# Moving five value pages and x's rows ahead of the decode stretch, and part of w_out within it

## The diff under test

The ring of value pages begins at slot 6, so that the first five pages lie where the second-last weights of the projection have already been used, and the last projection's weights move behind them. The five pages are issued once 50 of the 54 blocks are filled (`blk_filled`), the others as before. The loads of x's rows for the residual go ahead of the next key pages: the first tile before the last key page of batch 0, the others behind that batch's memory keys. The first HGRN unit of w_out goes ahead of batch 1's first four key pages, and the gate that releases it comes after two key transposes in place of four. In the last batch, both prompt tiles of the other w_out rows come behind `decode_values`; before, one stood in pieces within the batch.

```diff
--- before.py
+++ after.py
@@ -196,7 +196,10 @@
         vring = [view(WORK + s * FW, FW) for s in range(VRING)]
 
         def vpage(b, g):
-            return vring[(NPG * b + g) % VRING]
+            return vring[(NPG * b + g + 6) % VRING]
+
+        V_EARLY = 5
+        w_last = view(WORK + 8704, KC, P)
 
         vnew = view(TOK + 8 * FW, FW)
         qk_new = view(RAW, 16, NS)
@@ -649,7 +652,7 @@
                     sp.dma_start(decay_b[HB * a:HB * (a + 1), t, 0:PAST // 4].rearrange("p (g k) -> p g k", k=32), old[:, a]).then_inc(x_again, 16)
                     sp.dma_start(decay_b[HB * a:HB * (a + 1), t, PAST // 4:], decay[HB * t:HB * (t + 1), PAST:KEYS]).then_inc(x_again, 16)
             sp.wait_ge(blk_filled, 50)
-            sp.dma_start(wslot[0][:, :, 0:P], w_in_d[:, :, gt0 + 5 * P:gt0 + 6 * P]).then_inc(w_in_slot[0], 16)
+            sp.dma_start(w_last, w_in_d[:, :, gt0 + 5 * P:gt0 + 6 * P]).then_inc(w_in_slot[0], 16)
             def load_wo_hgrn(n):
                 sp.dma_start(wo_hgrn[n % 2], w_out_d[:, 6:12, n * 512:(n + 1) * 512]).then_inc(wo_in[n % 2], 16)
 
@@ -661,21 +664,25 @@
                 if g == 4:
                     sp.wait_ge(hn_done, NN)
                 load_key_page(0, g, True)
+            def load_tokens(t, n):
+                sp.dma_start(h_tok[0:n, t, :], x_tok_d[t]).then_inc(x_again, 16)
+
+            assert no == N_ROWS_OUT
+            sp.wait_ge(out_done, 16 * no)
+            sp.wait_ge(x_again, DECAY_IN)
+            load_tokens(0, P)
             sp.wait_ge(pa_out, NU)
             load_key_page(0, K_EARLY, True)
             load_mem_keys(0, True)
-            assert no == N_ROWS_OUT
-            sp.wait_ge(out_done, 16 * no)
-            sp.wait_ge(x_again, DECAY_IN)
+            load_tokens(1, P)
+            load_tokens(2, NS)
+            sp.wait_ge(gate_done, 2)
+            load_wo_hgrn(0)
             for g in range(4):
                 load_key_page(1, g)
-            sp.wait_ge(gate_done, 2)
-            load_wo_hgrn(0)
             load_mem_keys(1)
             for g in range(4, NPG):
                 load_key_page(1, g)
-            for t, (t0, n) in enumerate(TILES):
-                sp.dma_start(h_tok[0:n, t, :], x_tok_d[t]).then_inc(x_again, 16)
             load_wo_hgrn(1)
             for b in range(2, NB):
                 for g in range(NPG):
@@ -878,13 +885,15 @@
 
 
             pool.wait_ge(ptrow_in, 16)
-            pool.wait_ge(blk_filled, NFILL)
-            pool.wait_ge(mk_loaded, 16)
+            pool.wait_ge(blk_filled, 50)
 
             def load_values(b, g):
                 used = NPG * b + g - VRING
                 if used >= 0 and (g == 0 or used % NPG == 0):
                     pool.wait_ge(d_pv, used // NPG + 1)
+                if (b, g) == (0, V_EARLY):
+                    pool.wait_ge(blk_filled, NFILL)
+                    pool.wait_ge(mk_loaded, 16)
                 page = pool.value_load(ptab_row[0:1, ds(b * NPG + g, 1)], min_val=0, max_val=POOL - 1)
                 pool.dma_start(vpage(b, g), v_pages[ds(page, 1)].rearrange("g t n -> t (g n)")).then_inc(v_in[b % 2], 16)
 
@@ -1556,11 +1565,11 @@
 
             queries(0)
             dve.wait_ge(blk_filled, NFILL)
-            for g in range(4):
+            for g in range(2):
                 page_out(0, g)
             dve.wait_ge(sig_done, 1)
             dve.tensor_tensor(cat[:, 6:6 + HG, :], cat[:, 6:6 + HG, :], raw[:, HGT:HGT + HG, :], ALU.mult).then_inc(gate_done, 1)
-            for g in range(4, NPG):
+            for g in range(2, NPG):
                 page_out(0, g)
 
             def pages_out(b, pages):
@@ -2110,7 +2119,7 @@
                 if n % 3 == 0:
                     loads = (160, 176, 176, 192, 192, 224, 208, 240)[n // 3]
                     pe.wait_ge(w_in_slot[slot], loads)
-                project(n % 2, T, xT, wslot[slot], n % 3 * P, between=between)
+                project(n % 2, T, xT, w_last if n == NLAST - 1 else wslot[slot], n % 3 * P, between=between)
 
             for n in range(NLAST):
                 last_block(n)
@@ -2275,19 +2284,13 @@
             for b in range(NB):
                 more = b + 1 < NB
 
-                def rest_rows(*ks):
-                    if not more:
-                        rest_prompt(0, 0, ks)
-
                 hgrn_prompt(b, 0)
                 max_row(b)
                 hgrn_prompt(b, 1)
-                rest_rows(0, 1)
                 max_spread(b)
                 hgrn_prompt(b, 2)
                 hgrn_sample(b, 3 * (b % 2))
                 hgrn_prompt(b, 3)
-                rest_rows(2, 3)
                 probs_in(b)
                 hgrn_prompt(b, 4)
                 hgrn_sample(b, 3 * (b % 2) + 1)
@@ -2296,12 +2299,12 @@
                     mem_keys_in(b + 1, 1)
                 hgrn_sample(b, 3 * (b % 2) + 2)
                 hgrn_prompt(b, 5)
-                rest_rows(*range(4, HF + HM))
                 decode_values(b)
                 if more:
                     decode_scores(b + 1)
                 else:
-                    rest_prompt(0, 1, range(HF + HM))
+                    for t in range(2):
+                        rest_prompt(0, t, range(HF + HM))
                 decode_heads(b)
```

## The program it belongs to

```python
# h = x + W_out concat[FoX(xn), HGRN2(xn), MemXAttn(xn)],  xn = RMSNorm(x);   y = h + HierMoE(RMSNorm(h))
fq, fk, fv, flf, hq, hk, hv, hlf, hg, mq = project(rms_norm(hs, g_attn_norm[l]), w_in[l], ...)
k_all = jnp.concatenate([cache_fox_k[l][page_table].reshape(Bd, P, FOX_HEADS, HEAD_DIM), fk], axis=1)
v_all = jnp.concatenate([cache_fox_v[l][page_table].reshape(Bd, P, FOX_HEADS, HEAD_DIM), fv], axis=1)
fox_o = fox_attend(fq, k_all, v_all, c_all[:, P:], c_all, P + jnp.arange(L), jnp.arange(P + L))
hgrn_o, S_s = hgrn2_chunked(hq, hk, hv, hlf, state_hgrn[l])
mem_o = memory_attend(mq, cache_mem_k[l], cache_mem_v[l])
hs = hs + merge_heads(fox_o, hgrn_o, hg, mem_o, g_hgrn_out[l], w_out[l])   # cat(6 fox, 6 hgrn, 4 mem heads) @ w_out
hs = hs + hier_moe(rms_norm(hs, g_ffn_norm[l]), ...)                        # 32 experts, every weight is read once
```

## The kernel as it stood

| what | value |
| --- | --- |
| time, median of 3 runs | 1825.1 us (1823.36 to 1826.8) |
| time of the profiled execution | 1827.75 us |
| span of the profiled execution | 1826.1 us |
| busy: PE / PEld / DVE / ACT / POOL | 1441.0 / 803.5 / 478.5 / 200.4 / 83.1 us |
| DMA | 555.31 MB, mean 304 GB/s |

### One profiled run, no edit

The page is one execution under the profiler, slowest core; times in us unless marked ns, Lnnn a source line. Parts: engine busy times, 40 slices in busy tenths (PEclk is TensorE's granted clock), DMA queues, the critical chain, the costliest instruction groups (busy, mean ns, idle before and its releaser), DMA issues.

```text
span 1826.1 us, 22897 instructions
## 1 busy us (share of the span) xinstructions
PE 1441.0 (79%) x9330; PEld 803.5 (44%) x9330; DVE 478.5 (26%) x1239; ACT 200.4 (11%) x460; POOL 83.1 (5%) x147
## 2 busy tenths in 40 slices
PE   7999999999997799899766657656766757657646
PEld 6877777776775345455431222321312314122111
DVE  3116674542135465410301102011020110100201
ACT  3010101003322212111200000000000000000000
POOL 2000000310001222100000000000000000000000
PEclk9999999999998899999887888887987878877877
DMA  7642333432444999771799999999999999999996
GB/s 262 188 134 75 108 134 103 144 120 70 132 132 168 370 368 399 264 288 59 288 428 428 428 428 429 429 430 429 429 430 429 428 429 429 428 430 429 429 426 217
DMA packets 120185, 555.31 MB, mean 304 GB/s; under 512 B 11791, under 2 KB 65136, under 8 KB 94704
## 3 DMA queue, kind: packets, MB, share of 16 engines
q1 hardware_dynamic: 111648, 517.75, 70.9%
q0 software_dynamic: 8464, 36.54, 5.5%
HBM read 545.32 MB, written 8.72 MB: 303 GB/s over the span
## 4 chain that ended last, share of the span: by engine, by line
PE 64%; DMA 30%; DVE 3%; issue 1%; SPq 1%; POOL 0%; ACT 0%; DVEq 0%; POOLq 0%; ACTq 0%
PE PS L1799 21%; PE PS L2380 16%; DMA arena<-in_w_up_e_dram 9%; DMA arena<-in_w_down_e_dram 9%; DMA arena<-in_w_gate_e_dram 8%; PE PS L2421 7%; PE PS L2234 4%; DMA arena<-in_w_out_dram 2%; PE PS L2216 2%; PE PS L1853 1%; DMA arena<-in_cache_mem_k_dram 1%; DMA front<-in_cache_fox_k_dram 1%; PE PS L2149 1%; PE PS L2191 1%; PE PS L2360 1%
## 5 line engine op out<-in xcount | busy, mean ns | idle before, releaser
L1799 PE MATMUL PS<-arena 128*128 128x288 f32 (+1 forms) x1728 | 445.3, 407 | 1.0 <-ACT arena L956 0.5
L2380 PE MATMUL PS<-arena 128*32 128x512 f32 x1792 | 288.7, 728 | 197.7 <-DMA arena<-in_w_up_e_dram 130.7
L1799 PEld LDWEIGHTS PS<-arena 128*128 128x128 f32 x1728 | 321.6, 191 | 93.0 <-issue 20.8
L2380 PEld LDWEIGHTS PS<-arena 128*32 128x32 f32 x1792 | 70.2, 131 | 407.8 <-issue 194.3
L2421 PE MATMUL PS<-arena 128*32 128x512 f32 x872 | 141.5, 730 | 113.6 <-DMA arena<-in_w_down_e_dram 113.6
L2380 PE MATMUL PS<-front,arena 128*32 128x512 f32 x256 | 144.3, 728 | 0.0
L2421 PEld LDWEIGHTS PS<-arena 128*32 128x32 f32 x872 | 37.6, 131 | 211.3 <-issue 123.4
L1713 DVE TENSOR_TENSOR arena<-arena,PS 128x512 f32<-128x512 f32 x8 | 5.5, 688 | 402.7 <-PE PS L2380 402.7
L1723 DVE TENSOR_TENSOR arena<-arena,PS 128x512 f32<-128x512 f32 (+1 forms) x96 | 65.6, 684 | 159.5 <-PE PS L2360 159.5
L2344 PE MATMUL PS<-arena 128*128 128x128 f32 x768 | 92.5, 280 | 1.4 <-DVE arena L1687 1.4
L2344 PEld LDWEIGHTS PS<-arena 128*128 128x128 f32 x768 | 89.0, 195 | 8.5 <-issue 6.7
(11 more groups left out here) (364 smaller groups left out, 1270.6 us busy)
## 6 DMA issues: line engine op xcount, KB each, us to landing
arena<-in_w_gate_e_dram SPq DMA_DIRECT2D x56, 2048.0 KB, 14.9
arena<-in_w_up_e_dram SPq DMA_DIRECT2D x56, 2048.0 KB, 15.1
arena<-in_w_down_e_dram SPq DMA_DIRECT2D x53, 2048.0 KB, 15.4
arena<-in_cache_fox_v_dram POOLq DMA_DIRECT2D x64, 384.0 KB, 8.8
arena<-in_w_in_dram SPq DMA_DIRECT2D x6, 3072.0 KB, 10.8
front<-in_w_gate_e_dram SPq DMA_DIRECT2D x8, 2048.0 KB, 23.1
front<-in_w_up_e_dram SPq DMA_DIRECT2D x8, 2048.0 KB, 23.8
arena<-in_cache_fox_k_dram SPq DMA_DIRECT2D x40, 384.0 KB, 11.5
```

Of the source, the lines that this page charges most:

```text
L1799: last = pe.matmul(PS[0:m, bank, 0:w], wt[:, k, c:c + m], rhs[:, k, :], start=(k == 0), stop=(k == KC - 1))
L2380: last = pe.matmul(PS[x * SLOTS:(x + 1) * SLOTS, which, :], xgT[:, kk, x * SLOTS:(x + 1) * SLOTS], wt[:, k, :], start=(kk == 0), stop=(kk ...
```

## Timing with the edit

Change in run time: -1.1%.

Over the same rounds the kernel before took 1825.95 us and the changed kernel 1805.81 us (medians); the ratio is 0.9886, with a 95% interval of 0.9865 to 0.9907. The profiled execution took 1805.37 us, its span is 1803.7 us (before 1827.75 and 1826.1). The span's 22.4 us all arise within the decode batches: the second prompt tile of the other w_out rows ends at 790.6 us before and at 768.1 us after, and the first matmuls that gather tokens for the experts begin at 881.4 and 858.9 us, in the chain of waits; both are 22.5 us earlier.

The account below looks back on a forecast made before the run. DMA transfers were taken as the limit where the last projections hand over to the decode batches, TensorE nearly balanced. Gains of 11.6 + 7.8 - 2, about 17 us, gave 1808 us, from 1799 to 1817.

Parts of the forecast that it names:

- The bytes: Full DMA stretch, 650 to 700 us: moving 4.33 MB out of it into an emptier stretch gains 11.6 us at 372 GB/s.
- the 18.4 us of the last key page: Chain of waits in the full stretch: this wait, then 16.0 us for w_out's rows, was said to set the end.
- The unit's early place: First HGRN unit ahead of key pages: ends most of TensorE's 10.3 us wait, not added, as the 11.6 us cover it.
- The tiles behind the last values: Last batch: TensorE's 7.8 us wait for other w_out rows goes, as scores and values run meanwhile; about 2 us lost.
- gaps that the tiles no longer fill: Last batch's chain: w_out's rows no longer fill its gaps, both tiles standing behind the values; about 2 us lost.
- The way to slower: Key loads wait for VectorE's transposes; tiles run at half clock, 35 us instead of 17.6; ends at 1829 us; slower 0.03.

## Review

### Why the prediction was right, and which term was too small

The prediction was 1808 us (1799 to 1817); measured were 1805.8 us. Its two main causes held, but one term was too small and the path that it read for the other was wrong. The marks below are counted from the first transposed key page of batch 0, where the decode batches begin; each is from one execution, and two executions can differ by up to 3 us or so.

**The bytes (predicted 11.6 us, measured 12.7).** The main cause of the gain is that 4.33 MB no longer stand in the full DMA stretch. With these loads put back at their old time, and everything else of the change kept, the end of the last prompt tile moved back by 12.7 us and the kernel took 1819.4 us; the changed kernel took 1805.8 us. The estimate divided the bytes by the 372 GB/s that the full stretch moved; 12.7 us is 340 GB/s, near enough. Of the 12.7 us, 9.6 come without the early place of the HGRN unit as well (the tiles end 195.8 us after the first key transpose with the unit late and the bytes early, 205.4 us with the unit early and the bytes late or with both late). The loads cost nothing that shows where they went: TensorE was busy for all 50 us from 500 to 550 us, with the DMA share up from 0.41 to 0.52, and x's rows, loaded at 561 and 573 us and not in that stretch, left it as busy as before. Bytes count in both queues: the five value pages, issued by GpSimd, cost 4.4 us when put back alone (1810.4 us), x's rows, issued by SyncE, 8.0 us (1813.7 us). For x's rows no run separates the bytes from the time that their issue holds SyncE's queue (last section). The Trainium skill says on the page "DMA: Bandwidth & Descriptors", section "Queues, rings and completion order", that each DMA engine takes turns between the queue rows that have work. The runs fit that, as 1.97 MB in GpSimd's queue delayed the work that waits for SyncE's loads by 4.4 us; the turns themselves no run here shows.

**Where the bytes were paid.** Here the prediction misread the chain. It took the 18.4 us of the last key page as a wait that sets the end. They are the time from the page's issue to its landing; VectorE, which transposes the page, stood idle for 0.27 us ahead of it, as the timeline of the kernel before shows, and TensorE waited for no key page then:

```profile
743.95 0.98 DVE L1514 STREAM_TRANSPOSE arena<-front 128x768 f32<-128x768 f32 x1 [0.27 <-DMA front<-in_cache_fox_k_dram]
```

The bytes were paid at the start. Before, batch 2's values began 86.4 us after the first key transpose, and 69.7 us with the change: 16.7 us are gained by batch 2 already. TensorE's wait for the first HGRN unit fell from 10.3 to 1.6 us, and the one ahead of batch 2's scores, for its key pages, from 5.5 to 0.8 us; the rest are shorter waits and faster matmuls. The values of batches 2 and 6, and the wait, in the timeline of the kernel before:

```profile
643.30 1.18 PE L2143 MATMUL PS<-front,sel_rows 96*32 96x288 f32 x6 [5.51 <-issue]
...
661.67 2.79 PE L2191 MATMUL PS<-arena 128*32 128x512 f32 x32
...
741.18 2.79 PE L2191 MATMUL PS<-arena 128*32 128x512 f32 x32
```

and after:

```profile
629.44 0.69 PE L2152 MATMUL PS<-front,sel_rows 96*32 96x288 f32 x6 [0.76 <-issue]
...
645.12 2.79 PE L2200 MATMUL PS<-arena 128*32 128x512 f32 x32
...
726.75 2.79 PE L2200 MATMUL PS<-arena 128*32 128x512 f32 x32
```

Between batch 2's and batch 6's values the kernel before took 79.5 us and the changed one 81.6 us: there the kernel before had caught up, and TensorE waited only 1.5 us in all for key pages from 650 to 780 us; the changed kernel waited 4.4 us and gave 2 us back, perhaps because TensorE, now ahead, stands closer to the loads (DMA share 1.03 from 650 to 700 us). So the bytes' term came out near its size although not at the place where the prediction read it; the agreement is in part luck. What carried the early gain to the end is that TensorE's own work, hardly interrupted by loads, filled the batches in between.

**The unit's early place not added.** The prediction held that loading the first unit of w_out's HGRN rows ahead of the key pages shortens a wait but adds nothing while DMA is full. That held. With the bytes put back, this place let TensorE start 9.3 us earlier than with the tiles' move alone, and both kernels finished the last tile 205.4 us after the first transpose: worth nothing there. With the bytes out of the way it is worth little or nothing: with the unit alone put back behind the key pages, the tiles ended 3.2 us later (1808.5 us, an interval that overlaps the changed kernel's). The wait came back (8.1 us), and later batches made up most of it; why they could is not shown.

**The tiles behind the last values (predicted 7.8 - 2 us, measured 9.1 to 9.9).** The prediction took the wait for the rows of w_out, 7.8 us, less 2 us for gaps that the tiles no longer fill. This is the mis-sized term. With this part alone the kernel took 1817.5 us, a ratio of 0.995, and the tiles ended 9.9 us earlier, 9.1 of them gained behind the last scores; with one tile put back within the last batch and the rest of the change kept, the tiles ended 9.2 us later, 6.6 of them behind the last scores. Two things were wrong. The gaps hardly exist: between the last scores and the values TensorE idled 0.6 us with this part alone, and the changed kernel took 9.5 us there, where the batch before it took 10.7 us, with 1.0 us of memory-key transposes in it that the last has none of. And the wait cost more than its 7.8 us, since TensorE came out of it slow. In the kernel before (stretches; the last three columns are the granted clock, the DMA share and GB/s):

```profile
750.00:761.40 11.40, 3.64 (x23) 2.23 (x19) 1.47 (x3) 0.00 (x0) 0.54 (x1) 0.85 1.03 386
761.40:765.20 3.80, 3.73 (x6) 1.33 (x6) 0.00 (x0) 0.00 (x0) 0.00 (x0) 0.55 1.05 386
765.20:772.00 6.80, 6.80 (x44) 3.41 (x45) 1.88 (x11) 2.60 (x12) 0.00 (x0) 1.00 0.12 42
```

TensorE was busy for 3.6 of 11.4 us, then had a clock of 0.55 for the 3.8 us in which the first four matmuls of the tile took 3.64 us; the next four took 1.72 us (chain of waits). 7.8 + 1.9 - 0.6 us are the 9.1 us. The Trainium skill, page "TensorE: Matmul & The Clock Gate", section "Part 1: The HAM clock gate", has the engine throttled by default and released by activity, at 1.2 or 2.4 GHz; the trace agrees, with a granted clock of 0.55 (near the lower level) right behind the wait and 1.00 from 765.2 us on.

**The way to slower** that was named, loads paced by VectorE's transposes and not by bytes, and the two tiles at half clock, did not come about: the last key page was transposed 155.8 us after the first, 168.7 us before, and both tiles ran at 1.00 for 17.4 us, as nothing let TensorE idle ahead of them. (By the chain of waits before, its price was 6 us and not 4: 35 us behind the landing of w_out's rows at 761.4 us is 796.4, and the tiles ended at 790.6.) The tiles' move alone gained 9.9 us, and putting the bytes back lost 12.7 us and ended the tiles at that same mark, so the two make up the 22.6 us by which the tiles end earlier. The experts, still at 429 GB/s, pass it on: the span is 22.4 us shorter, the median 20.1 us.

### What to carry to other kernels

Count the bytes of a full DMA stretch and look for loads in it whose buffers are free earlier, in a stretch with a low DMA share: counted as bytes over the full stretch's GB/s this came to 11.6 us here, and 12.7 us were measured, with loads from two queues. An earlier start of one load within a full stretch is not such a gain; follow it a few batches on before counting it. And a wait of TensorE can cost more than its length: those of 7.8 and 4.7 us for w_out's rows were each followed by matmuls that took 1.9 us longer. So work that waits for a late load belongs behind work that does not.

### What was not expected of the hardware

SyncE's own issue took long while DMA was full. In the kernel before, the three loads of x's rows took 5.5 us (two of 1024 KB) and 2.4 us (256 KB) to issue at a DMA share of 1.03; with all 4.33 MB put back they held SyncE's queue for 2.2, 2.3 and 3.2 us in the chain of waits (1.03 as well), with x's rows alone put back for 1.9, 0.8 and 1.3 us (1.02). In the changed kernel the same loads, issued into the quieter stretch (share 0.44 from 561 to 574 us), took 0.37, 0.47 and 0.43 us. All these are lines of SyncE's queue in the timelines and chains of waits. The loads behind them in SyncE's queue wait that long. This may be a part of what x's rows cost at their old place; no run separates it from their bytes.
